# Attention in a hybrid encoder layer: the product with values turned round, probabilities as the stationary operand

## What was changed

The product with values swaps its operands: for each tile, eight matmuls with 128 queries' probabilities (128x128) as the stationary operand, and the values' tile with one column of ones (65 columns) moving. The accumulators, still in banks 4 and 5, have queries on partitions: 8 groups of 65 columns, and the last column of a group is the denominator. At the end of a block VectorE copies them, inverts the 8 columns of denominators where they are and multiplies into a bf16 buffer `ONT3`, where two heads stand side by side. TensorE turns a pair of heads back in eight 128x128 transposes per block of queries (step `tr`, in banks 6 and 7; `trl` for the last), and VectorE copies them into `ON3`. The way of the denominators through DRAM, and ScalarE's inverse for the last block, are gone. The halo queries' scores (step `hs`) now do a group's four matmuls over 128 rows first and then its four over 32 rows. Left out of the diff: the names of signals, the DRAM buffer's removal, and one wait of the later stage that names the new step.

```diff
@@ -197,8 +196,9 @@
         KRSS = f32(NKT)
         nt_o = regs[0][0]
         PT = [bf(1024) for _ in range(4)]
-        OC = f32(1024)
-        RB = f32(1024)
+        OC3 = f32(8 * 65).rearrange("p (j c) -> p j c", c=65)
+        ONT3 = bf(16 * 128).rearrange("p (j c) -> p j c", c=128)
+        words(504)
         qaf_o = regs[0][0]
         QAF, QE1, QE2 = (f32(qb_sizes[0]) for _ in range(3))
         KN3 = bf(4 * 96).rearrange("p (t c) -> p t c", c=96)
@@ -473,8 +472,12 @@
                     busy.add(t)
                 at.setdefault(t, []).append((step[0], h) + step[1:])
                 return t
-            PE_PIECES = ("kv", "kt", "q", "qss", "mss", "mk", "mks", "mv", "ct", "hqp", "hs", "hp", "hd", "hv")
+            PE_PIECES = ("tr", "kv", "kt", "q", "qss", "mss", "mk", "mks", "mv", "ct", "hqp", "hs", "hp", "hd", "hv")
             taken, busy = set(), set()
+            if h >= 2:
+                Q = 2 * h - 2 if h % 2 == 0 else 2 * h - 3
+                t = put(NKT * (h % 2 == 0) + 5, "tr", Q, 0)
+                put(t + 1, "tr", Q, 1)
             if h == 8:
                 t, t0 = 3, NKT * (NP - 1) + 32
                 for j in range(16):
@@ -551,10 +554,6 @@
                         yield from ahead.pop(p * NKT + t, [])
                         if t == 1 and Q >= 1:
                             yield ("out", (Q - 1) // NP, Q - 1)
-                        if Q >= 1 and t == 12:
-                            yield ("rec", (Q - 1) // NP, Q - 1, 0)
-                        if Q >= 1 and t == 30:
-                            yield ("mul", (Q - 1) // NP, Q - 1)
                 for _, steps in sorted(ahead.items()):
                     yield from steps
             for i in (NT_ALL - 2, NT_ALL - 1):
@@ -562,9 +561,8 @@
             Q = 8 * NP - 1
             yield ("out", 7, Q)
             yield ("x1sq", BO[0], 0)
-            yield ("rec", 7, Q, "all")
             yield from tiles("c", 1, 0, 2)
-            yield ("mul", 7, Q)
+            yield ("trl", 7, Q)
             yield ("on_sq", BO[2], 0)
             yield ("x1sq", BO[0], 1)
             yield from tiles("c", 1, 2, 4)
@@ -710,20 +708,6 @@
                     sp.dma_start(out=row.rearrange("(p j) -> p j", p=128), in_=QS).then_inc(q_in.s, q_in.tick16(h, qi, "row"))
                     sp.wait_ge(q_in.s, q_in.at(h, qi, "row"))
                     sp.dma_start(out=QRB[:, 0:n], in_=row[0:n].partition_broadcast(128)).then_inc(q_in.s, q_in.tick16(h, qi))
-                elif what == "out" and step[2] < 8 * NP - 1:
-                    Q = step[2]
-                    sp.wait_ge(acc_out.s, acc_out.at(Q, 1))
-                    sp.dma_start(out=dens_d[2 * Q:2 * Q + 1, :], in_=OC[64:65, :]).then_inc(den_io.s, den_io.tick16(Q, "d"))
-                    sp.wait_ge(den_io.s, den_io.at(Q, "d"))
-                    if Q:
-                        sp.wait_ge(den_io.s, den_io.at(Q - 1, "row"))
-                    sp.dma_start(out=DEN, in_=dens_d[2 * Q].rearrange("(p j) -> p j", p=128)).then_inc(den_io.s, den_io.tick16(Q, "in"))
-                elif what == "rec" and step[3] != "all":
-                    Q = step[2]
-                    sp.wait_ge(o_rec.s, o_rec.at(Q))
-                    sp.dma_start(out=dens_d[2 * Q + 1].rearrange("(p j) -> p j", p=128), in_=DEN).then_inc(den_io.s, den_io.tick16(Q, "row"))
-                    sp.wait_ge(den_io.s, den_io.at(Q, "row"))
-                    sp.dma_start(out=RB[0:64, :], in_=dens_d[2 * Q + 1].partition_broadcast(64)).then_inc(den_io.s, den_io.tick16(Q, "rb"))
             sp.wait_ge(pv.s, pv.at(7 * NP * NKT - 1))
             sp.wait_ge(side.s, side.at("qss", 7, nqb - 1))
             x_load(sp, 0)
@@ -1085,6 +1069,15 @@
                     pe_qss(pe, 0, step[2], ps[5])
                     last_q = step[2]
 
+        def acc3(half):
+            return ps[4 + half].rearrange("p (j c) -> p j c", c=128)
+
+        def pe_tr(pe, Q, half, bank):
+            pe.wait_ge(o_nrm.s, o_nrm.at(Q))
+            for j in range(4 * half, 4 * half + 4):
+                ins = pe.transpose(bank.bitcast(BF16)[:, j % 4 * 128:j % 4 * 128 + 128], ONT3[:, Q % NP * 8 + j, :], IDENT)
+            ins.then_inc(tr_mm.s, tr_mm.tick(Q, half))
+
         def pe_stage_b(pe):
             for step in attention_steps():
                 what, h = step[0], step[1]
@@ -1110,13 +1103,14 @@
                     i = step[2]
                     t, Q = i % NKT, i // NKT
                     pe.wait_ge(ex.s, ex.at(i))
-                    for half in range(2):
-                        if t == 0 and Q >= 1:
-                            pe.wait_ge(acc_out.s, acc_out.at(Q - 1, half))
-                        elif i == 0:
+                    for j in range(8):
+                        if t == 0 and Q >= 1 and j % 4 == 0:
+                            pe.wait_ge(acc_out.s, acc_out.at(Q - 1, j // 4))
+                        elif i == 0 and j == 0:
                             pe.wait_ge(b_init.s, b_init.at("v", 7))
-                        ins = pe.matmul(ps[4 + half], lhsT=vv3[:, t, :], rhs=PT[i % 4][:, 512 * half:512 * (half + 1)], start=(t == 0),
-                                        stop=(t == NKT - 1))
+
+                        ins = pe.matmul(acc3(j // 4)[:, j % 4, 0:65], lhsT=PT[i % 4][:, 128 * j:128 * j + 128], rhs=vv3[:, t, 0:65],
+                                        start=(t == 0 and j % 4 == 0), stop=(t == NKT - 1 and j % 4 == 3))
                     ins.then_inc(pv.s, pv.tick(i))
                 elif what == "kv":
                     side_ready(pe, step)
@@ -1124,6 +1118,12 @@
                 elif what == "kt":
                     side_ready(pe, step)
                     pe_kt(pe, h, step[2], pb, KN3)
+                elif what == "tr":
+                    side_ready(pe, step)
+                    pe_tr(pe, step[2], step[3], pb)
+                elif what == "trl":
+                    for half in range(2):
+                        pe_tr(pe, step[2], half, ps[4 + half])
                 elif what == "q":
                     side_ready(pe, step)
                     pe_q(pe, h, step[2], pb)
@@ -1153,10 +1153,14 @@
                         side_ready(pe, step)
                         pe.wait_ge(side.s, side.at("hqp", 8))
                         pe.wait_ge(kr_sum.s, kr_sum.at("add"))
-                    for t in range(step[2] * HB, (step[2] + 1) * HB):
-                        out = ps[6 + t // (NKT // 2)][:, t % (NKT // 2) * 16:t % (NKT // 2) * 16 + 16]
-                        pe.matmul(out, lhsT=CKVN[:, t * 128:(t + 1) * 128], rhs=QP, start=True, stop=False)
-                        ins = pe.matmul(out, lhsT=KT[1][96:128, t * 128:(t + 1) * 128], rhs=QH[96:128], start=False, stop=True)
+                    m = NKT // 2
+                    ts = range(step[2] * HB, (step[2] + 1) * HB)
+                    for t in ts:
+                        pe.matmul(ps[6 + t // m][:, t % m * 16:t % m * 16 + 16], lhsT=CKVN[:, t * 128:(t + 1) * 128], rhs=QP,
+                                  start=(t % m == 0), stop=False)
+                    for t in ts:
+                        ins = pe.matmul(ps[6 + t // m][:, t % m * 16:t % m * 16 + 16], lhsT=KT[1][96:128, t * 128:(t + 1) * 128],
+                                        rhs=QH[96:128], start=False, stop=(t % m == m - 1))
                     if step[2] % 8 == 7:
                         ins.then_inc(h_mm.s, h_mm.tick("s", step[2] // 8))
                 elif what == "hp":
@@ -1528,12 +1532,6 @@
                 elif what == "hx":
                     act.wait_ge(side.s, side.at("hw", 8, 1))
                     act.activation(out=PH, in_=PHS, func=AF.Exp).then_inc(hs_ex.s, hs_ex.tick("all"))
-                elif what == "rec" and step[3] == "all":
-                    Q = step[2]
-                    act.wait_ge(acc_out.s, acc_out.at(Q, 1))
-                    act.activation(out=RB[0:64], in_=OC[64:128], func=AF.Ln).then_inc(a_rec.s, a_rec.tick(Q, "ln"))
-                    act.wait_ge(a_rec.s, a_rec.at(Q, "ln"))
-                    act.activation(out=RB[0:64], in_=RB[0:64], func=AF.Exp, scale=-1.0).then_inc(a_rec.s, a_rec.tick(Q, "all"))
                 elif what in D_KINDS:
                     act_d(act, step)
 
@@ -2003,21 +2001,26 @@
                 kt, qt = KT[h % 2], QT[h % 2]
                 if what == "out":
                     Q = step[2]
+                    p0 = 64 * (h % 2)
                     dve.wait_ge(pv.s, pv.at(Q * NKT + NKT - 1))
                     if Q >= 1:
-                        dve.wait_ge(o_mul.s, o_mul.at(Q - 1))
+                        dve.wait_ge(o_nrm.s, o_nrm.at(Q - 1))
                     for half in range(2):
-                        dve.tensor_copy(out=OC[:, 512 * half:512 * half + 512], in_=ps[4 + half]).then_inc(acc_out.s, acc_out.tick(Q, half))
-                elif what == "rec" and step[3] != "all":
```

(30 more changed lines are left out.)

## The program it belongs to

```python
SEQ = 8192
MLA_HEADS = 8
QK_HEAD = 96
V_DIM = 64

    q = rms_norm(q, q_norm)
    k = rms_norm(k, k_norm)
    ...
    scale = QK_HEAD ** -0.5
    kh = k.transpose(0, 2, 1, 3)
    vh = v.transpose(0, 2, 1, 3)
    ...
    def attend(q_blk):
        s = jnp.einsum('bhqd,bhkd->bhqk', q_blk, kh).astype(jnp.float32) * scale
        p = jax.nn.softmax(s, axis=-1)
        return jnp.einsum('bhqk,bhkd->bhqd', p.astype(vh.dtype), vh)

    o = lax.map(attend, qb)
    return o.transpose(1, 0, 3, 2, 4).reshape(B_, S_, MLA_WIDTH)
```

## Baseline

| | before |
|---|---|
| time, median of 3 runs | 2570.35 us (2561.28 to 2571.92) |
| the profiled execution's own time | 2571.39 us |
| its span, slowest core | 2569.8 us |
| TensorE busy, whole span | 2109.8 us (82%), 10713 matmuls |
| ScalarE busy, whole span | 1883.2 us (73%) |
| VectorE busy, whole span | 1705.2 us (66%) |
| exponentials of the attention (L1521) | x1024, busy 997.5 us, mean 1023 ns, 72.4 us idle before them, 56.8 of it until the scores (L1106) |
| first and last exponential start | 771.0 and 1846.3 us |
| scores (L1106) | x2048 matmuls, busy 613.1 us, mean 380 ns |
| product with values (L1118) | x2048 matmuls, busy 612.8 us, mean 380 ns |
| granted TensorE clock, 820 to 1800 us | 1.00 |

### Its profile

One profiled execution on the slowest core, in us unless ns is written; L12 is line 12 of the kernel. 1 busy time (PEld: TensorE's weight loads), 2 busy tenths in 40 slices (PEclk: granted clock), 3 DMA queues, 4 the chain that ended last, 5 costly groups with the idle time before them and its releaser, 6 DMA issues.

```text
span 2569.8 us, 39694 instructions; the slowest of 8 cores (2554.8 to 2569.8 us)
## 1 busy us (share of the span) xinstructions
PE 2109.8 (82%) x10713; PEld 963.7 (38%) x10713; DVE 1705.2 (66%) x3291; ACT 1883.2 (73%) x2341; POOL 524.1 (20%) x535
## 2 busy tenths in 40 slices
PE   3655565653149999999999999999978789999999
PEld 1222222221024444444444444444433345555554
DVE  2798989899876465554545454521246489889985
ACT  3678787888649989999999999989746554444431
POOL 4333333454141121111111111100101011101100
PEclk9777777875559999999999999999989799999988
DMA  7322223320110001000000000006103024323306
GB/s 144 50 37 33 41 33 44 47 34 5 10 34 8 15 12 29 14 13 12 15 12 15 12 15 12 15 11 137 65 1 34 1 34 50 42 26 46 46 1 131
DMA packets 115650, 86.01 MB, mean 33 GB/s; under 512 B 66783, under 2 KB 107231, under 8 KB 115438
## 3 DMA queue, kind: packets, MB, share of 16 engines
q0 software_dynamic: 83056, 46.67, 14.0%
q1 hardware_dynamic: 32382, 36.80, 6.2%
HBM read 121.54 MB, written 8.58 MB: 51 GB/s over the span
## 4 chain that ended last, share of the span: by engine, by line
PE 61%; DVE 16%; issue 11%; ACT 8%; DMA 2%; POOL 1%; DVEq 1%; ACTq 0%; SPq 0%; POOLq 0%
PE psum L1106 17%; PE psum L1118 15%; PE psum L1307 9%; PE psum L1321 6%; DVE arena L1858 3%; DVE arena L1735 3%; PE psum L960 3%; ACT arena L1521 2%; DMA arena<-w_in 2%; DVE arena L2194 1%; PE psum L1258 1%; PE psum L1048 1%; PE psum L1238 1%; PE psum L1241 1%; PE psum L1041 1%
## 5 line engine op out<-in xcount | busy, mean ns | idle before, releaser
L1521 ACT ACTIVATE arena<-psum 128x1024 bf16<-128x1024 f32 x1024 | 997.5, 1023 | 72.4 <-PE psum L1106 56.8
L1106 PE MATMUL psum<-arena 96*128 96x512 bf16 x2048 | 613.1, 380 | 9.9 <-ACT arena L1521 6.6
L1118 PE MATMUL psum<-arena 128*128 128x512 bf16 x2048 | 612.8, 380 | 6.8 <-DVE arena L2010 5.6
L1307 PE MATMUL psum<-arena 128*128 128x412 bf16 (+1 forms) x1760 | 330.0, 341 | 5.4 <-DVE arena L2194 2.5
L1625 ACT ACTIVATE arena<-psum,arena 128x410 f32<-128x410 f32 (+1 forms) x220 | 150.3, 692 | 240.1 <-PE psum L1307 196.9
L2194 DVE SCALAR_TENSOR_TENSOR arena<-psum,arena 128x410 f32<-128x410 f32 (+1 forms) x440 | 274.2, 642 | 36.6 <-ACT arena L1625 13.0
L1118 PEld LDWEIGHTS psum<-arena 128*128 128x128 bf16 x2048 | 200.8, 98 | 257.2 <-issue 19.2
L960 PE MATMUL psum<-arena 128*128 128x512 bf16 (+1 forms) x1008 | 250.5, 408 | 20.1 <-DVE arena L1706 14.6
L772 POOL TENSOR_TENSOR arena<-arena 128x4 f32<-128x4 f32 x128 | 134.3, 1050 | 590.5 <-DVE arena L1965 590.5
L1106 PEld LDWEIGHTS psum<-arena 96*128 96x128 bf16 x2048 | 152.0, 97 | 254.6 <-issue 235.3
L1307 PEld LDWEIGHTS psum<-arena 128*128 128x128 bf16 x1760 | 171.2, 98 | 150.5 <-issue 14.0
(11 more groups left out here) (248 smaller groups left out, 2834.7 us busy)
## 6 DMA issues: line engine op xcount, KB each, us to landing
arena<-xt POOLq DMA_DIRECT2D x20, 1024.0 KB, 9.6
arena<-w_up POOLq DMA_DIRECT2D x44, 256.0 KB, 5.6
arena<-roots SPq DMA_DIRECT2D x35, 205.0 KB, 3.6
arena<-xt SPq DMA_DIRECT2D x4, 1640.0 KB, 11.4
out<-arena SPq DMA_DIRECT2D x16, 410.0 KB, 6.8
arena<-w_down POOLq DMA_DIRECT2D x22, 256.0 KB, 8.9
arena<-dens SPq DMA_DIRECT2D x15, 256.0 KB
arena<-w_in SPq DMA_DIRECT2D x1, 3072.0 KB, 23.4
```

The lines of the kernel that those rows point to most:

```text
L1106: ins = pe.matmul(ps[2 * (i % 2) + half], lhsT=kt[0:96, t * 128:(t + 1) * 128], rhs=qt[0:96, q0 + 512 * half:q0 + 512 * (half + 1)], start ...
L1118: ins = pe.matmul(ps[4 + half], lhsT=vv3[:, t, :], rhs=PT[i % 4][:, 512 * half:512 * (half + 1)], start=(t == 0), stop=(t == NKT - 1))
L1307: ins = pe.matmul(ps[g % 5][:, 0:n + 2], lhsT=WUP4[j % 4][:, kc, s, :], rhs=HNT3[:, kc, t0:t0 + n + 2], start=(kc == 0), stop=(kc == 7))
L1521: act.activation(out=PT[i % 4], in_=psum[:, b:b + 1024], func=AF.Exp).then_inc(ex.s, ex.tick(i))
```

## Expected

ScalarE's exponentials, 0.957 us per tile, were taken to floor the attention stage at 980 us. Of the 96 us above it about 20 would stay and 76 go, giving 2496 us for the kernel, range 2476 to 2540 us.

## On the chip

Change in run time: -2.5%.

The kernel takes 2503.76 us (median of 4 runs, 2501.21 to 2506.44) against 2570.35 us before: ratio 0.9751, 95% interval 0.972 to 0.9781. It is 67 us faster; 74 us were forecast. In some executions one die runs at a lower clock for a while, whatever the kernel; all medians, ranges and ratios here are of executions in which this did not happen. The profile is of an execution whose slowest core has a span of 2503.3 us.

A forecast was written before the change was run, and what follows sets the result against it.

The forecast's parts named there:

- The mechanism: Attention stage: TensorE's side work makes most of 96 us above ScalarE's floor; after the change 0.22 us of it fits under 0.957 us.
- the main term: Attention stage, about 1076 us between first exponential's start and last one's end: 76 us less.
- TensorE's time per tile: Attention stage: scores plus product with values fall from 0.88 us to 0.66 us per tile.
- Loads of probabilities hide: Product with values: each 128x128 load hides behind a matmul, so eight 65-column matmuls cost 28 ns each, 0.22 us together.
- The rival: Product with values: loads wait, 1.34 us per tile, stage at least 1370 us, kernel some 2870; slower by over 0.5%: 0.09.
- ScalarE becomes the bound: Attention stage: TensorE's 0.66 us plus 0.22 us side work fits under ScalarE's 0.957 us per tile, floor 980 us.
- the step that was mis-sized: Attention stage: of 96 us above the floor, about 20 stay for the start and changes of block, 76 us go.
- I expect no fall to 1.2 GHz: TensorE's clock: despite gaps in each tile it stays full, as the halo stretch ran half-filled at granted clock 1.00.
- The halo stretch itself: Halo queries' scores in the attention stage: grouped by the rows they use, they leave most of their 112 ns per matmul.
- Denominators without DRAM, smaller copies, the transposes: Attention stage: lost copies and DMA trip lie off the path; 32 groups of four transposes add 7 us within TensorE's slack.

## Looking back

### Why the prediction was nearly right

The kernel went from 2570.35 to 2503.76 us (ratio 0.9751, 0.972 to 0.9781). The forecast was 2496 us within 2476 to 2540. The mechanism was right; the main term was forecast too large, and part of the difference was made up by time that the forecast didn't count.

**Main cause: TensorE's time per tile.** The attention stage is a race between ScalarE's exponential, one every 0.957 us at best, and TensorE's work for a tile. The swapped product streams 8 x 65 = 520 columns instead of 1024, and costs 0.24 us instead of 0.44 us. With only the columns put back to 128, and all else of the change kept, the kernel took 2562.67 us, and the stage, from the first to the last exponential's start, went from 1022.6 to 1071.5 us, where it had been 1075.3 us before the change. That is 49 of the 53 us which the stage gained. The distance from one exponential to the next in a usual stretch (1100 to 1500 us) shows the same: 400/395 = 1.013 us before, 400/410 = 0.976 us after, and 400/394 = 1.015 us with 128 columns.

**Loads of probabilities hide: right.** The forecast was 28 ns per matmul, with the load of its 128x128 probabilities hidden behind the matmul before. It is 30 ns, eight in 0.24 us. The rival, each load waiting for the matmul before it at 0.112 us, did not come; 0.112 us was measured only where matmuls over 128 and over 32 rows take turns.

**ScalarE becomes the bound: right.** With 33 instead of 65 columns in nearly all tiles the usual stretch held the same 411 exponentials in 400 us; the stage took 1025.0 us and the kernel 2512.72 us, no less than with 65. With 96 columns the stage took 1041.7 us and the kernel 2526.68 us. The bend between 65 and 96 columns is softer than a threshold would have it.

**The size: the step that was mis-sized.** The prediction left 20 us above the floor of 980 us for the start and the block changes, and so counted 76 us for the stage. 43 us were left, and the gain was 53 us. The prediction took one usual stretch and the halo stretch and spread them over all blocks. In the two blocks which also make the memory's keys and values the stage stays 15 us above the floor (138 us for 128 exponentials of 0.957 us), and in the last block, where norms and the output projection begin, 14 us above it (75 us for 64), as much as before the change. There the scores stand in line behind other matmuls of TensorE, and the longest waits come where such a matmul itself waits for VectorE. In the memory's blocks (the time in brackets is idle time before the line, and what ended it):

```profile
909.58 1.05 PE L1198 MATMUL psum<-arena 128*128 128x256 bf16 x8 [1.17 <-DVE arena L2094]
911.22 2.97 ACT L1525 ACTIVATE arena<-psum 128x1024 bf16<-128x1024 f32 x3 [1.88 <-PE psum L1099]
```

The memory's matmul (L1198) starts 1.17 us late, the scores stand behind it, and ScalarE is idle for 1.88 us. In the last block the order of steps is seen in the chain of waits of the kernel after, with each piece's start and length:

```profile
1760.96 0.15 DVE arena L2127
1761.12 1.81 issue
1762.93 1.76 DVE arena L2127 x3
1764.69 0.35 issue
1765.03 1.52 PE psum L1242 x4
1766.56 0.85 PE psum L1099 x2
```

VectorE's scaling of the first block holds up a projection matmul (L1242), TensorE runs dry, and its next scores take 0.85 us for two, at half clock. ScalarE is idle for 3.87 us there, its longest wait of the block.

**Time from outside the stage: not counted, and by luck it came the right way.** Of the 66.5 us between the two slowest cores 15 us lie behind the attention stage. Cross-attention, from the last exponential to the first feed-forward matmul, fell from 226.0 to 220.7 us: from 1790 to 2016 us seven of eight cores after show a granted clock of 0.90 or 0.91 and one 0.85, where before, from 1840 to 2070 us, they show 0.85 to 0.89. The other 10 us come from the slowest core before, whose feed-forward matmuls ran at 0.98 and took 448 us, where they take 438 us after. One other core before shows 0.98 there; the other six, and all eight after, show 1.00. The slowest core's windows of the two stages before (busy time and counts of PE, PEld, DVE, ACT and POOL, granted clock, DMA share, GB/s):

```profile
1840.00:2070.00 230.00, 177.34 (x837) 84.45 (x834) 117.90 (x203) 120.33 (x192) 16.09 (x11) 0.87 0.14 25
2072.00:2520.00 448.00, 436.78 (x2432) 237.16 (x2431) 400.64 (x711) 201.31 (x330) 43.57 (x58) 0.98 0.30 35
```

and after:

```profile
1790.00:2016.00 226.00, 171.02 (x893) 84.40 (x891) 118.12 (x206) 118.78 (x190) 16.10 (x11) 0.91 0.15 25
2016.00:2454.00 438.00, 426.92 (x2430) 234.13 (x2428) 400.09 (x711) 201.22 (x330) 43.45 (x58) 1.00 0.30 36
```

The change touches these stages only at their beginning, where the last block's outputs are finished, and that is not where the time went: with the product put back to 128 columns and this end of the block kept, seven of eight cores take 226.7 to 226.9 us for cross-attention, within the 222.9 to 229.2 us of the kernel before. In every kernel run here its length goes with its granted clock: 220 to 221 us at 0.90 or 0.91, 226 to 227 us at 0.86, 229 to 230 us at 0.85. Why a core gets the one or the other was not settled; cores that run one and the same kernel differ too. So the total came out closer to the forecast than its main term did.

**"I expect no fall to 1.2 GHz": right in the halo stretch, wrong in the last block, and the reason given was too weak.** In the last block of the kernel after, behind the wait for VectorE shown above, seven of eight cores fall to half clock for a few us: 0.89 to 0.94 over 1755 to 1785 us, where over the matching 1800 to 1835 us before six show 1.00 and two 0.95. The one core without the fall took 1020.6 us for the stage, the others 1022.4 to 1023.2, so it seems to cost some 2 us. For the halo stretch the prediction argued from the kernel before, which ran it at a granted clock of 1.00. The swapped product gives TensorE fewer columns to stream in it. With the halo scores put back in their alternating order (over 128 and over 32 rows in turn) beside the swapped product, all eight cores fell to 1.2 GHz there, a tile took 2.31 us instead of the 1.59 us that it takes at full clock, and the kernel took 2525.68 us, 22 us more than the change. On the slowest core TensorE's records show it busy 28.00 of 28 us in that window. With the same alternating order and 128 columns moving in those tiles, more work, the clock stayed at 1.00, a tile took 1.79 us, and the kernel took 2522.96 us. So the two parts of the change lean on each other: the grouping of the halo scores alone was worth 6.7 us of the stage in the kernel before (1075.3 to 1068.6 us), and 18 us beside the swapped product (1040.6 to 1022.6 us), since there it also keeps the clock.

**The halo stretch itself: right.** Grouped, eight score matmuls take 0.36 to 0.39 us instead of 0.89 us, and the block went from 79 to 64 us. Of these 15 us the grouping alone gave 6.7 in the kernel before.

**Denominators without DRAM, smaller copies, the transposes: right that they don't matter.** With the product at 128 columns the stage takes 1071.5 us, with the old product and the same grouped halo scores 1068.6 us. All that the change does besides, the swap at equal columns included, costs about 3 us of the stage, and those two kernels took 2562.67 and 2563.78 us. The prediction counted 32 groups of four transposes, 7 us of TensorE; there are 16 groups, 64 transposes, half of that.

### What to carry to other kernels

Where two engines run nearly level, price the change in the slower one's columns per tile, and find the other's spacing in a stretch where nothing else interferes: it is the floor, and the gain ends there. Then go through the stage block by block, as those with other side work will keep their own waits. If one operand of a matmul is narrower than 128 columns (here values of 64, and one for the denominators), let it move and keep the wide one stationary. Here this held for loads over 128 rows; where matmuls over 32 and 128 rows take turns, group them by rows. After such a change look at the stretches of small matmuls again: they may now run at half the clock, though the engine seems busy throughout.

### What the runs showed of the hardware

- Eight 128x128 weight loads, each followed by a matmul of 65 columns, follow each other at 30 ns, and at 0.34/8 = 42 ns with 96 columns. At 2.4 GHz the columns alone are 27 and 40 ns, so the load, 97 ns long by its record, is hidden but for 3 ns at most.
- Small matmuls over 128 rows and over 32 rows in turn cost 0.112 us each; grouped by rows, eight cost 0.36 to 0.39 us, 45 to 49 ns each.
- With halo scores over 128 and 32 rows in turn beside the 65-column product, the granted clock fell to 0.50 with TensorE busy 28.00 of 28 us by its records; with 128 columns in the same stretch it stayed at 1.00. The Trainium skill (TensorE: Matmul & The Clock Gate, "HAM oscillation — how this bites in real kernels") puts falls of the clock down to idle gaps. The fall at 1765 us, behind 2.28 us in which TensorE waited for VectorE, agrees with it in kind. In the halo stretch no such gap shows; the records can't exclude short ones between its 16-column matmuls, and what brings the fall about there stays open.
- At half clock the two 512-column matmuls go from 0.44 to 0.83 us and eight of 65 columns from 0.24 to 0.45 us, but the alternating 16-column ones only from 0.112 to 0.127 us: their time is mostly not columns.
